# Attention of a hybrid decoder layer: a step's four transposes in one run, the values of the step before ahead of them

**Trace summary.** One profiled execution on the slowest core, in us unless ns is written; L12 is line 12 of the kernel. 1 busy time (PEld: TensorE's weight loads), 2 busy tenths in 40 slices (PEclk: granted clock), 3 DMA queues, 4 the chain that ended last, 5 costly groups with the idle time before them and its releaser, 6 DMA issues.

```text
span 2133.9 us, 32604 instructions
## 1 busy us (share of the span) xinstructions
PE 2013.9 (94%) x13822; PEld 1910.4 (90%) x13822; DVE 946.8 (44%) x1177; ACT 518.0 (24%) x717; POOL 708.3 (33%) x352
## 2 busy tenths in 40 slices
PE   4999999999999989999999995899999999999993
PEld 4999899999899977779999995799999999999992
DVE  7894441245554526653456615742323222232336
ACT  4211211234333436663110122310101001010110
POOL 1221111211111114443466553544434343434440
PEclk8999999999999999999999997999999999999997
DMA  3323437367666543302443411211111111111123
GB/s 134 96 90 104 111 97 220 123 195 234 203 213 196 175 146 91 100 21 100 151 171 121 171 49 44 87 50 50 40 50 40 50 40 51 40 50 49 41 71 122
DMA packets 144560, 223.43 MB, mean 105 GB/s; under 512 B 33808, under 2 KB 98576, under 8 KB 144432
## 3 DMA queue, kind: packets, MB, share of 16 engines
q1 hardware_dynamic: 132336, 193.42, 29.1%
q10 hardware_dynamic: 12096, 28.12, 3.6%
HBM read 173.84 MB, written 45.56 MB: 103 GB/s over the span
## 4 chain that ended last, share of the span: by engine, by line
PE 91%; DVE 6%; issue 1%; ACT 1%; POOL 1%; DMA 0%; SPq 0%; DVEq 0%; POOLq 0%
PE ps L1519 76%; PE ps L1715 3%; PE ps L1742 2%; PE ps L1754 2%; PE ps L1539 1%; PE ps L1658 1%; DVE resid L1440 1%; PE ps L1620 1%; PE ps L1639 1%; DVE n_rstd L1022 1%; DVE n_tmp L1438 1%; DVE n_sum L1014 1%; DVE hid_lo L1444 1%; PE ps L1548 1%; PE ps L1607 0%
## 5 line engine op out<-in xcount | busy, mean ns | idle before, releaser
L671 POOL TENSOR_TENSOR w_hi<-w_raw,zeros 128x1024 fp32r<-128x1024 f32 x94 | 228.0, 2426 | 575.7 <-PE ps L1519 515.9
L1519 PE MATMUL ps<-op_hi,w_hi 128*128 128x352 f32 x1536 | 345.5, 333 | 9.1 <-DVE op_lo L1380 4.8
L662 POOL TENSOR_TENSOR w_lo<-w_raw,w_hi 128x1024 fp32r<-128x1024 f32 x54 | 135.4, 2508 | 651.5 <-ACT w_hi L748 651.5
L1519 PE MATMUL ps<-op_lo,w_hi 128*128 128x352 f32 x1536 | 334.7, 326 | 0.0
L1519 PE MATMUL ps<-op_hi,w_lo 128*128 128x352 f32 x1536 | 333.0, 325 | 0.0
L1519 PEld LDWEIGHTS ps<-op_hi,w_hi 128*128 128x128 f32 x1536 | 260.8, 190 | 20.5 <-issue 14.2
L1519 PEld LDWEIGHTS ps<-op_lo,w_hi 128*128 128x128 f32 x1536 | 263.7, 189 | 0.0
L1519 PEld LDWEIGHTS ps<-op_hi,w_lo 128*128 128x128 f32 x1536 | 262.9, 189 | 0.0
L673 POOL TENSOR_TENSOR w_lo<-w_raw,w_hi 128x1024 fp32r<-128x1024 f32 x94 | 251.8, 2678 | 7.4
L1519 PE MATMUL ps<-hid_hi,w_hi 128*128 128x352 f32 x1056 | 228.2, 324 | 4.0 <-issue 3.4
L1519 PE MATMUL ps<-hid_lo,w_hi 128*128 128x352 f32 x1056 | 229.3, 325 | 0.0
(11 more groups left out here) (248 smaller groups left out, 2309.4 us busy)
## 6 DMA issues: line engine op xcount, KB each, us to landing
w_raw<-in_w SPq DMA_DIRECT2D x148, 512.0 KB, 3.6
kc<-in_k_cache SPq DMA_DIRECT2D x48, 448.0 KB, 5.3
vc<-in_v_cache SPq DMA_DIRECT2D x48, 448.0 KB, 6.6
out_keep<-stage ACTq DMA_DIRECT2D x24, 528.0 KB, 2.7
tmp_gate_d<-stage ACTq DMA_DIRECT2D x24, 528.0 KB, 4.5
gate_t<-tmp_gate_d SPq DMA_DIRECT2D x24, 528.0 KB, 3.6
qkv<-out_keep SPq DMA_DIRECT2D x15, 512.0 KB, 4.8
acc<-in_x SPq DMA_DIRECT2D x8, 528.0 KB, 6.7
```

Source lines behind the costliest of these rows:

```text
L662: pool.tensor_tensor(w_lo[:, b].rearrange("p k m -> p (k m)"), w_raw[:, b], w_hi[:, b].rearrange("p k m -> p (k m)").bitcast(F32), ALU.sub ...
L671: pool.tensor_tensor(hi.rearrange("p (a m) -> p a m", a=2), w_raw[:, b].rearrange("p (a m) -> p a m", a=2), zeros[:].unsqueeze(1).broadcas ...
L1519: mm = pe.matmul(ps[:, 3 * dst + q, 0:BLK], w[:, b, w0 + n], x[:, k, q * BLK:(q + 1) * BLK], start=(n == 0 and part == 0), stop=(n == len( ...
```

**Old kernel.**

| what | before |
|---|---|
| median of 3 runs | 2135.61 us (2132.1 to 2136.25) |
| the profiled execution's own time | 2135.72 us |
| its span in the trace | 2133.9 us |
| TensorE busy | 2013.9 us, 94% of the span |
| VectorE busy | 946.8 us, 44% |
| ScalarE busy | 518.0 us, 24% |
| GpSimd busy | 708.3 us, 33% |
| TensorE in the chain that ended last | 91% |
| from 785 to 962 us (the attention): TensorE busy | 167.79 of 177.00 us |
| the same stretch: VectorE, ScalarE, GpSimd busy | 108.37, 119.09, 72.20 us |
| the same stretch: mean granted TensorE clock | 0.99 |

**Computes.**

```python
s = q @ k.T * scale + log_count[query - key]   # three (window, dilation) pairs as one bias; masked where none holds
m = max(s, axis=-1)
p = exp(s - m)
o = (p / sum(p, axis=-1)) @ v                  # v: 1024 x 64
```

**Patch.** On TensorE the values of group g - 1 are issued ahead of all four granules of group g, where they lay between the second and the third. On ScalarE the copy of the finished outputs goes ahead of both of its granule copies. VectorE's order stays.

```diff
@@ ScalarE @@
                 if 0 < g + 1 < NG:
                     at_exps(g + 1)
-                if 0 <= g < NG:
-                    at_copy(g, 0)
                 if g >= 1:
                     at_outputs(g - 1)
                 if 0 <= g < NG:
+                    at_copy(g, 0)
                     at_copy(g, 2)
@@ TensorE @@
                 if 0 <= g < NG - 2:
                     at_scores(g + 2)
-                if 0 <= g < NG:
-                    at_transposes(g, (0, 1))
                 if g >= 1:
                     at_outputs(g - 1)
                 if 0 <= g < NG:
-                    at_transposes(g, (2, 3))
+                    at_transposes(g, range(4))
```

**After the run.** Run time went up by 0.51%.

| | before | after |
|---|---|---|
| median | 2135.45 us (6 runs) | 2145.93 us (6 runs, 2144.14 to 2148.2) |
| ratio to before | 1 | 1.0051, 95% interval 1.0038 to 1.0064 |
| profiled execution, its span | 2135.72 us, 2133.9 us | 2144.9 us, 2143.1 us |
| TensorE busy | 2013.9 us | 2012.9 us |
| first scores of the attention to its last values | 784.92 to 959.89: 174.97 us | 784.75 to 970.39: 185.64 us |

The account below looks back on a forecast made before the run. The prediction took TensorE to bound the kernel where the change acts. To 2135.6 us it added 10.3 for lost cover in 24 groups and 1.3 at the end: 2147.2 us, range 2142 to 2151.

Parts of the forecast that it names:

- a step was its work end to end: Steady attention: scores 1.92 us, transposes 1.02, values 1.90, transposes 1.02 on TensorE, in all 5.86 us a step.
- the loss of a step, 0.43 us: Attention groups 1 to 24: four granules in a row take 2.48 us against 2.04; 24 x 0.43 = 10.3 us lost.
- ScalarE and VectorE would be free when the granules came: Attention steps: both engines are done with exponentials and maxima before the granule copies are due.
- strongest case for the other side: Attention steps: ScalarE answers the first pair early, 0.1 us of each 0.43 remains, 2139.3 us; within 0.2% 0.07, faster 0.02.
- the end of the attention 1.3 us: Attention's end: two more waits for last copies uncovered by scores, less ScalarE waits already there, estimated at 1.3 us.
- the start unchanged: Start of the attention: no change; group 0 already has its transpose pairs together.

**Why the prediction was right.**

The main cause of the loss is a wait for a bank of PSUM, the memory that TensorE writes and that ScalarE and VectorE copy from. In each step of the attention's loop, which handles one group of eight key blocks, four granules of transposes (four 128x128 blocks each) go through two banks. With the values gone from between the two pairs, TensorE waits until ScalarE has copied the first granule out of its bank, and then, for less, until VectorE has copied the second. With a third bank and the same new order the kernel took 2128.52 us in place of 2145.93, and no copy was left in the chain of waits of the steady part. The old order gained only 5.5 us from the third bank (2129.49 us), so the two orders, 10.5 us apart with two banks, lie about 1 us apart with three.

The Trainium skill, "Perfetto Trace Analysis", section "Matmuls", advises to rotate independent matmul groups through different PSUM banks so that the copy of one overlaps the next. The trace agrees (6.29 us a step through two banks, 5.75 through three). This case adds that the number of banks must fit the length of the run: two were enough for two granules, not for four.

Point by point:

- The prediction said that TensorE bounds the attention and that a step was its work end to end. Right: plain steps (those without value transposes) went from 5.88 to 6.29 us while TensorE's busy time over the kernel stayed (2013.9 and 2012.9 us). That this is waiting was shown by adding three more transposes to the gap of each step: 0.33 us of work a step, and the step stayed at 6.29 us.
- It took the loss of a step, 0.43 us, from a place in the trace of before where four granules already followed each other (2.48 us, against 2.04 for two pairs apart). Measured: 0.41 us in plain steps and in steps with value transposes alike. The 23 steps between the fourth scores and the last went from 142.40 to 151.76 us, 9.4 us more. The place in the old trace was a true specimen of the new order.
- It assumed that ScalarE and VectorE would be free when the granules came. Right: in the step read closely they idled 0.30 and 0.29 us before their copies. Its strongest case for the other side, an early answer of ScalarE that leaves 0.1 us of wait a step, didn't come: the copy began 0.03 us after the first granule ended, and it still takes 0.60 us, so there was nothing to answer earlier. ScalarE's changed order played no part; with TensorE's order alone the kernel took 2144.74 us.
- It gave the end of the attention 1.3 us for waits that no scores cover. From the last scores to the last values the time rose by 1.9 us, of which 0.4 are the ordinary loss of the one group that still lies in it, so the end took 1.5.
- It left the start unchanged. In the two profiles the first three steps became 0.6 us shorter. In each, one group's twelve score matmuls, which take 2.01 us at a granted clock of 1.00, ran at a lowered one: for 3.55 us before (0.57 over those 4 us) and, a step earlier, for 2.92 after (0.66 over those 5 us). That is the 0.63. No products with the values had been issued by then, so the order had hardly acted, and in the profile with TensorE's order alone the three steps took 16.94 us, no less than the 16.86 of before. So the 0.6 is what the clock did in these executions, and not the order's doing.

So the terms were 10.3 + 1.3 = 11.6 us, and the traces show 9.8 + 1.5 = 11.3, less 0.6 by the clock; the medians are 10.5 us apart. The mechanism was right and each of the two sizes was within 0.5 us.

One thing lay hidden in the 0.43. It is the net of two effects: transposes in one run are 0.11 us faster than in two pairs (1.93 against 2.04 us, seen once the third bank had taken the wait away), and the wait costs 2.47 - 1.93 = 0.54 us. So the order has a small gain of its own in each step, and with two banks the wait outweighs it five times. At the end it costs with three banks too: three groups' values wait there for copies that no scores cover, and from the last scores to the last values it took 16.04 us, against 14.94 with the old order and three banks.

**What to carry to other kernels.**

Before putting work of one kind in one run, count the buffers it goes through: in a run through b buffers piece n can't start before the copy of piece n - b has ended, so work must lie between that covers the copy. Here the round from the start of a granule until its bank could be written again was 1.28 us (864.25 to 865.53), and two granules of an unbroken run cover 0.97 of it (half of 1.93). Look for a place in the old trace where the pieces already follow each other: it gives the price of the new order with all its hand-overs, better than a sum of single durations does. Such a sum would have given 1.28 - 0.97 = 0.31 us, and the wait cost 0.54: a second wait, on VectorE, comes behind the first, and the rest isn't accounted for.

**What the runs showed of the hardware.**

Breaking a run of transposes on TensorE cost 0.11 us where the trace shows no wait for a bank: with three banks sixteen 128x128 float32 transposes take 1.93 us in one run, and two runs of eight with values between take 2.04. In the rows of the weight loads most changes from one kind of matmul to another begin with 0.17 us of idle time for which the trace names no releaser. That the change of kind is what costs isn't shown. Eight value transposes behind sixteen of probabilities take 1.03 us too, with 0.18 us of such idle time, and 0.91 without it behind eight; there a wait for the copy of a bank may hide in it.

The granted clock at the start of the attention differs between kernels that do the same there. The rows by stretch give the length, TensorE's busy time with its matmuls, the granted clock, the DMA share and GB/s, here of the kernel before:

```profile
794.00:798.00 4.00, 3.71 (x13) 0.57 0.03 6
```

and of the same order with three banks:

```profile
794.00:798.00 4.00, 3.18 (x22) 1.00 0.15 30
```

In both, TensorE had idled 1.05, 2.68 and 1.69 us before the first three groups' scores. In the first the clock stood mostly at its lower level, 1.2 GHz, and the third group's twelve score matmuls took 3.55 us; in the second it stayed at 2.4 GHz and the same took 2.01. What decided it isn't shown by these runs; 1.5 us of the difference between these two profiles is owed to it.
